# Five stages of a four-layer streaming encoder in another sequence, and one-column activations that load a table early

## What was changed

Five places of the program are put in another sequence, and `table(func)` writes one column of a small tile with the function that comes next, so that ScalarE's table for it is loaded before the wait ahead of the real instruction. The table is for Ln ahead of each norm, Gelu ahead of the v and u groups, and Silu and Sigmoid in the odd layers.

- Opening (layer 0, tiles 0 and 1): the squares and the norm of tile 1 go ahead of u of tile 0, with half of the squares between the copies of the pooling input; those of tile 2 go between the copies of tile 1; the extra tile's norm goes after the group gi = 2 (ahead of it were 1, 2 and 3); the gate weights have a semaphore of their own, `GWT`; the pooling state of layer 0 lies in `acc`.
- The even mixers' last tile: the feed-forward norm of tile 1 becomes `direct`, and its squares, eight matmuls and products go into the first feed-forward unit, with the mixer's output projection behind; that of tile 0 is summed one place earlier in the same tile.
- Layer 2's pooling of tile 0: all four groups are done by VectorE in the last unit of layer 1 (before, two).
- Odd tail: the last tile's second statistic is summed after the D projections of s = 24; its `normalise` and `silu` move to s = 25 and its half of the output projection (`w1`) to s = 26 to 29.
- Last unit: PSUM banks are shared out so that the final norm's sum has its own; the last four output chunks are done one after the other; the final products come one by one between the adds.

```diff
     def direct(l, which, j):
-        return which == "xe" or l == 0 and which == "mix" and j < 2 or which == "fin" and j in (0, NT - 1)
+        return which == "xe" or l % 2 == 0 and which == "ffn" and j == 1 or l == 0 and which == "mix" and j < 2 or which == "fin" and j in (0, NT - 1)
...
+    def w1_parts(s):
+        if 9 <= s < 25:
+            return [conv_tile(s - 9)]
+        return [(NT - 1, s - 26)] if 26 <= s < 30 else []
...
 # TensorE, even: v groups and the mixer's projections
-                if (l, j, gi) == (0, 0, 0):
+                if (l, j, gi) == (0, 0, 3):
                     norm(0, "xe", 0)
...
-            if late:
-                norm(l, "mix", 1)
+                if late and c % 2 == 1:
+                    for k in range(2 * c - 2, 2 * c + 2):
+                        norm_part(l, "mix", 1, k)
...
 # TensorE, odd
-                if s >= 8 and (s - 8) % 4 == 0 and (s - 8) // 4 < NT:
+                if s >= 8 and (s - 8) % 4 == 0 and (s - 8) // 4 < NT - 1:
                     ln_sum(l, "s2", (s - 8) // 4)
...
-                if 9 <= s < 29:
-                    jj, part = conv_tile(s - 9)
-                    w1(l, jj, range(2 * part, 2 * part + 2))
+                if s == 24:
+                    ln_sum(l, "s2", NT - 1)
                 if s >= 25:
                     jj, part = conv_tile(s - 25)
                     w2(l, jj, range(2 * part, 2 * part + 2))
+                for jj, part in w1_parts(s):
+                    w1(l, jj, range(2 * part, 2 * part + 2))
...
 # TensorE, ffn
+                        if (p, i) == (0, 0) and l % 2 == 0 and c >= 1:
+                            norm_part(l, "ffn", 1, c - 1)
...
+                        if last and o0 == 4:
+                            for o in range(4, KC):
+                                for k in range(KC):
+                                    ins = pe.matmul(PS(bs[o - 4], n), lhsT=RB(slot_of[(l, "2", p, k // 4)], k % 4, o), rhs=ACTB(k, n),
+                                                    start=(k == 0), stop=(k == KC - 1))
+                                ins.then_inc(*GRP.inc((l, "ff", p, "mm", j, o)))
+                            break
...
 # ScalarE
+        def table(func):
+            w.wait_ge(DMX, "eps")
+            if nt[0] > 0:
+                w.wait_ge(TBL, nt[0])
+            nt[0] += 1
+            act.activation(out=small[:, 61:62], in_=eps, func=func).then_inc(*TBL.inc(nt[0]))
...
+                if s == 24:
+                    ln_rstd(l, NT - 1)
+                if s == 25:
+                    for gg in range(2):
+                        silu(l, NT - 1, gg)
+                    tap0(l, j, g)
+                    for gg in range(2, 4):
+                        silu(l, NT - 1, gg)
...
+                    if (p, i) == (0, 0) and l % 2 == 0:
+                        rstd(l, "ffn", 1)
+                        squares(l, "ffn", 2)
...
 # VectorE, last unit of an odd layer; then the last unit of all
                         z_first(l + 1, 0)
+                        for g in (2, 3):
+                            wsum(l + 1, 0, g)
+                            pooled(l + 1, 0, g)
                     if last:
-                        for k in range(4, 8):
-                            norm_k(*nm, k)
-                        for k in range(0, 4):
+                        for k in range(4, KC):
                             norm_k(l, "fin", NT - 1, k)
-                    add_x(l, ("ff", p), j, range(4, KC))
+                            add_x(l, ("ff", p), j, range(k, k + 1))
+                    else:
+                        add_x(l, ("ff", p), j, range(4, KC))
```

More of the change, by code:

```diff
@@ L288, in RT, with SQH, sq_place @@
         return ws[:, 2112 + q * 512:2112 + q * 512 + n]
-    def SQH(q, n):
-        return sqh[:, q * 512:q * 512 + n]
+    def SQH(q, n, a=0):
+        return sqh[:, q * 512 + a:q * 512 + a + n]
+    def sq_place(which, k):
+        return 128 * (k // 4) if which == "xe" else 0
     def at_partitions(tensor, o, dims):
@@ L378, in build_program @@
     GM = cnt("gmask_landed", 16)
+    TBL = cnt("table_cell_written")
+    GWT = cnt("gate_weights_landed", 16)
     LNT = cnt("lntab_landed", 16)
@@ L470, in even_squares @@
             return [("mix", j + 1)]
-        if l > 0 and j == 0 and late:
+        if l > 0 and j == 1 and not late:
             return [("mix", 4)]
-        if j == 3 and late == (l == 0):
+        if j == (4 if l == 0 else 3) and not late:
             return [("ffn", 0)]
-        if j == 4 and not late:
-            return [("ffn", 1)]
         return []
@@ L529, in pe_prog, with newbank @@
         nh = [0]
+        fin_bank = [None]
         def set_pool(lst):
             pool[0], pool[1] = list(lst), 0
-        def newbank(key, count, reader):
+        def newbank(key, count, reader, own=None):
+            if own is not None:
+                take(own, count, reader)
+                bank[key] = own
+                return own
             b = pool[0][pool[1] % len(pool[0])]
@@ L618, in even @@
                 if (l, j) != (0, 1):
-                    for which, i in even_squares(l, j - 1, True):
-                        norm(l, which, i)
-                wout_even(l, j - 1, range(0, 4))
+                    wout_even(l, j - 1, range(0, 4))
             for g in range(4):
@@ L633, in even @@
             if j > 0:
-                wout_even(l, j - 1, range(4, 8))
-            if (l, j) == (0, 1):
-                norm(l, "mix", 2)
+                wout_even(l, j - 1, range(0 if (l, j) == (0, 1) else 4, 8))
+            if (l, j) in ((0, 1), (0, NT - 1)):
+                for which, i in even_squares(l, j, False):
+                    norm(l, which, i)
             for c in range(4):
                 proj(l, "U", j, c, OUT0[l], AEV, (l, "u", j, c))
-            if late:
-                norm(l, "mix", 1)
+                if late and c % 2 == 1:
+                    for k in range(2 * c - 2, 2 * c + 2):
+                        norm_part(l, "mix", 1, k)
             if late:
@@ L763, in ffn @@
                     c0, n = span(j, OUT0[l])
+                    last = (l, p, i) == (nlayers - 1, 3, NT - 1)
+                    if last:
+                        order = [(pool[1] + m) % 8 for m in range(8)]
+                        fin_bank[0] = order[7]
+                        set_pool(order[:7])
                     for c in range(8):
@@ L850, in square_k @@
             nh[0] += 1
-            if q in used:
+            if q in used and sq_place(which, k) == 0:
                 w.wait_ge(*used[q])
@@ L855, in square_k @@
                 w.wait_ge(count, key)
-            act.activation(out=SQH(q, n), in_=xs(k, c0, n), func=AF.Square).then_inc(*SQ.inc((l, which, j, k)))
+            act.activation(out=SQH(q, n, sq_place(which, k)), in_=xs(k, c0, n), func=AF.Square).then_inc(*SQ.inc((l, which, j, k)))
         def squares(l, which, j):
@@ L864, in rstd @@
             r = nrs_row(l, which, j)
+            if which != "xe" and (l, which, j) != (0, "mix", 0):
+                table(AF.Ln)
             w.wait_ge(GRP, sum_key(l, which, j))
@@ L931, in even @@
                 v_gelu(l, j)
[L932 to L936, removed]
-            for g in range(4):
+            if (l, j) != (0, 1):
+                for which, jj in even_squares(l, j, False):
+                    squares(l, which, jj)
+            for g in range(4):
+                if (l, j, g) == (0, 0, 2):
+                    for k in range(0, 4):
+                        square_k(l, "mix", 1, k)
+                if (l, j) == (0, 1) and g >= 2:
+                    for k in range(4 * g - 8, 4 * g - 4):
+                        square_k(l, "mix", 2, k)
                 zcopy(l, j, g)
+            if (l, j) == (0, 0):
+                for k in range(4, KC):
+                    square_k(l, "mix", 1, k)
+                rstd(l, "mix", 1)
             for which, jj in even_squares(l, j, False):
@@ L953, in even @@
                                func=AF.Gelu_apprx_tanh).then_inc(*AEV.inc((l, "u", j, c)))
[L954 to L957, removed]
+            if (l, j) != (0, 0):
+                for which, jj in even_squares(l, j, True):
+                    squares(l, which, jj)
             for g in range(4):
@@ L964, in even @@
                     w.wait_ge(MSK, (l, 1))
-                elif g == 1:
+                elif g == 1 and l > 0:
                     w.wait_ge(ZO, (l, 0))
@@ L990, in silu @@
             scale, bias = pt(C_CLG + i * 4 + g), pt(C_CLB + i * 4 + g)
+            if g == 0:
+                table(AF.Silu)
             w.wait_ge(DMX, (l, "nrm", j, g))
@@ L1021, in sig @@
             n = span(j, C0[l])[1]
+            if (j, g) == (0, 0) or (j, g) == (0, 3) or j > 0 and g < 2:
+                table(AF.Sigmoid)
             w.wait_ge(GRP, (l, "Cg", j, g))
@@ L1070, in odd @@
                     rstd(l, "mix", 3)
-                tail = (s - 8) // 4 if s >= 8 and (s - 8) % 4 == 0 and (s - 8) // 4 < NT else None
```

(62 more changed lines are left out.)

53 lines of the change are left out of this document (33 added, 20 removed).

## What the kernel has to compute

```python
for layer in range(4):
    i = layer // 2
    h = rms_norm(x, norm_mix_g[layer])
    if layer % 2 == 0: y, v_rows, pool_rows = even_mixer(h, ...)
    else:              y, c_rows, d_rows = odd_mixer(h, ...)
    x = x + y
    h = rms_norm(x, norm_ffn_g[layer])
    x = x + jnp.square(jax.nn.relu(h @ w_ff1[layer])) @ w_ff2[layer]   # 1024 -> 4096 -> 1024
y = rms_norm(x, final_norm_g)

def even_mixer(h, ...):
    z = h @ w_in                                   # u, v, pooling input
    a = gelu(z[..., :1024]); u = a[..., :512]
    v = layer_norm(a[..., 512:], g, b)
    ya = u * (per-head 128x128 masked matrix @ v + bias)
    yb = (pool means over 2, 4, 8, 16 frames - z_pool) @ pool_w * b_scale
    return concat([ya, yb]) @ w_out, v, last 15 pooling rows

def odd_mixer(h, ...):
    z = h @ w_in
    c = silu(layer_norm(causal_dwconv31(z0 * sigmoid(z1)) + bias))
    d = z2 * causal_dwconv3(z3 * z4)
    return concat([c, d]) @ w_out, last conv rows
```

## The kernel as it stood

| what | value |
|---|---|
| median time | 3080.14 us (lowest 3079.58) |
| profiled execution, its own time | 3082.29 us |
| its span (slowest core, core 4) | 3080.6 us (cores 3070.7 to 3080.6) |
| TensorE (PE) busy | 2947.7 us, 96% |
| VectorE (DVE) / ScalarE (ACT) / GpSimd (POOL) busy | 1738.9 / 970.8 / 570.6 us |
| mean granted TensorE clock | 0.987 of full speed |
| TensorE share of the chain that ended last | 81% |
| largest idle of TensorE ahead of one line's groups: L580 (projections) | 23.1 us |
| same, L570 (the direct sums of squares) | 17.9 us |

### Its profile

One profiled execution on the slowest core, in us unless ns is written; L12 is line 12 of the kernel. 1 busy time (PEld: TensorE's weight loads), 2 busy tenths in 40 slices (PEclk: granted clock), 3 DMA queues, 4 the chain that ended last, 5 costly groups with the idle time before them and its releaser, 6 DMA issues.

```text
span 3080.6 us, 45981 instructions; the slowest of 8 cores (3070.7 to 3080.6 us)
## 1 busy us (share of the span) xinstructions
PE 2947.7 (96%) x15643; PEld 1432.2 (46%) x15869; DVE 1738.9 (56%) x2684; ACT 970.8 (32%) x1830; POOL 570.6 (19%) x483
## 2 busy tenths in 40 slices
PE   6889999999889999999989999999999899999997
PEld 2434445444334545455444445455444445545444
DVE  5777533338556773334687874333565567533347
ACT  4443211123553431111343431111346434211123
POOL 2243100013321220000331320000332123000021
PEclk9999999999999999999999999999999999999999
DMA  9023214030551213023030323042035303213003
GB/s 230 8 41 50 34 22 57 1 55 16 116 99 28 41 17 55 14 43 55 7 65 1 60 31 55 1 57 45 11 78 103 62 15 56 39 17 55 15 14 123
DMA packets 117968, 145.75 MB, mean 47 GB/s; under 512 B 12208, under 2 KB 90944, under 8 KB 117488
## 3 DMA queue, kind: packets, MB, share of 16 engines
q0 software_dynamic: 79360, 107.21, 22.3%
q1 hardware_dynamic: 38384, 35.58, 4.3%
HBM read 205.41 MB, written 11.90 MB: 71 GB/s over the span
## 4 chain that ended last, share of the span: by engine, by line
PE 81%; DVE 8%; issue 5%; ACT 2%; POOL 2%; DMA 0%; SPq 0%; DVEq 0%; ACTq 0%; POOLq 0%
PE ps L793 31%; PE ps L769 30%; PE ps L580 11%; PE ps L670 3%; DVE h_sb L1202 2%; PE ps L691 2%; DVE ws L1609 2%; PE ps L609 2%; POOL acc L1710 2%; PE ps L681 1%; PE ps L707 1%; POOL accb L1710 1%; DVE x_sb L1214 1%; DVE x_sb L1183 0%; DVE small L1293 0%
## 5 line engine op out<-in xcount | busy, mean ns | idle before, releaser
L793 PE MATMUL ps<-ws,ring 128*128 128x512 bf16 (+5 forms) x5056 | 1031.5, 361 | 14.2 <-DVE ws L1609 5.0
L769 PE MATMUL ps<-h_sb,ring 128*128 128x512 bf16 (+5 forms) x5056 | 1029.5, 363 | 10.0 <-DVE ws L1397 4.6
L1214 DVE TENSOR_TENSOR x_sb<-ps,x_sb 128x512 f32<-128x512 f32 (+5 forms) x880 | 512.2, 639 | 620.2 <-PE ps L793 604.4
L1131 ACT ACTIVATE ws<-ps 128x512 f32<-128x512 f32 (+5 forms) x640 | 359.6, 562 | 1347.6 <-PE ps L769 1293.4
L769 PEld LDWEIGHTS ps<-h_sb,ring 128*128 128x128 bf16 x5120 | 502.4, 98 | 525.7 <-issue 10.8
L793 PEld LDWEIGHTS ps<-ws,ring 128*128 128x128 bf16 x5120 | 497.8, 98 | 533.3 <-issue 27.6
L1609 DVE TENSOR_TENSOR ws<-ws 128x512 bf16<-128x512 f32 (+3 forms) x624 | 473.7, 759 | 412.2 <-ACT ws L1131 412.0
L580 PE MATMUL ps<-h_sb,ring 128*128 128x512 bf16 (+7 forms) x2197 | 467.0, 367 | 23.1 <-DVE x_sb L1214 12.1
L580 PEld LDWEIGHTS ps<-h_sb,ring 128*128 128x128 bf16 x2240 | 219.2, 99 | 256.6 <-issue 40.9
L1202 DVE SCALAR_TENSOR_TENSOR h_sb<-x_sb,ptab_sb,nrs 128x512 bf16<-128x512 f32 (+6 forms) x328 | 307.0, 963 | 25.0 <-ACT nrs L873 24.8
L1710 POOL TENSOR_TENSOR acc<-acc,sqb 128x512 f32<-128x512 f32 (+5 forms) x215 | 286.8, 1334 | 123.9 <-ACT sqb L839 104.4
(11 more groups left out here) (162 smaller groups left out, 1246.5 us busy)
## 6 DMA issues: line engine op xcount, KB each, us to landing
ring<-w_ff POOLq DMA_DIRECT2D x64, 1024.0 KB, 11.4
ws<-ws SPq DMA_DIRECT2D x96, 135.0 KB, 2.8
ring<-w_in_odd POOLq DMA_DIRECT2D x10, 1024.0 KB, 12.6
ring<-w_in_even POOLq DMA_DIRECT2D x6, 1024.0 KB, 16.5
yT<-x_sb SPq DMA_DIRECT2D x6, 1024.0 KB, 4.2
ring<-w_out_even POOLq DMA_DIRECT2D x4, 1024.0 KB, 29.7
x_sb<-xin POOLq DMA_DIRECT2D x2, 2048.0 KB, 49.6
ring<-w_out_odd POOLq DMA_DIRECT2D x4, 1024.0 KB, 14.2
```

What stands on the lines that cost most here:

```text
L769: ins = pe.matmul(PS(b, n), lhsT=RA(s, k, c % 4), rhs=hs(k, c0, n), start=(k == 0), stop=(k == KC - 1))
L793: ins = pe.matmul(PS(bs[o - o0], n), lhsT=RB(s, k % 4, o), rhs=ACTB(k, n), start=(k == 0), stop=(k == KC - 1))
L1131: act.activation(out=RT(q, n), in_=PS(bank[(l, "1", p, j, c)], n), func=AF.Relu).then_inc(*AEV.inc((l, "relu", p, j, c)))
L1214: dve.tensor_tensor(out=xs(o, c0, n), in0=PS(bank[(l, *name, "mm", j, o)], n), in1=xs(o, c0, n), op=ALU.add).then_inc(*XUP.inc((l, *name, ...
```

## Expected

TensorE, busy 96% of the span with about 133 us idle, was taken to bound the kernel. Gains of about 43 us, less 8 us for new waits, left 35 us (1.1%): 3045 us, range 3024 to 3070 us.

## Timing with the edit

About level: a run takes 0.31% less time than it did.

The changed kernel takes 0.9969 of the time before, with a 95% interval of 0.9956 to 0.9983: about 10 us faster, within 2%. It took 3070.36 to 3072.01 us, against 3078.94 to 3081.25 us before. The forecast was 3045 us (3024 to 3070): right in sign, and more than three times too large.

The account below looks back on a forecast made before the run.

Parts of the forecast that it names:

- layer 2's pooling: Layer 2: TensorE waits 7.2 us for pooling on VectorE; with two more groups done earlier, 5 us gained.
- the last unit: After the last matmuls: some 13 us of adds, norms and store; staggered chunks save 3 us.
- opening: First 60 us: 25 us idle, some 13 of them the first load; earlier norms of extra tile and tile 1 may give 8.
- odd tail: Last tile of layers 1 and 3: most of TensorE's waits go, 16 us, and perhaps 6 us of clock.
- even mixers' last tile: 130 to 260 us, 12 us idle: direct norm gives 4 us per even layer, less 3 for 16 added matmuls: 5 us.
- One-column activations: Small writes added by the change: cost about 0.2 us each, mostly off the path.
- New waits: Reordered VectorE, busy in the mixers, may take 8 us back from the summed gain of about 43 us.
- counter-case: Mixers: VectorE and ScalarE hold banks longer, waits return elsewhere with a slower clock: 3090 us; no separate chance given.

## Looking back

### Why the prediction was wrong

The forecast was 3045 us, a gain of 35 us; measured was a gain of about 10 us. Its terms for layer 2's pooling and the last unit were about right. The opening's and the odd tail's were too large, the even mixers' last tile had the wrong sign, and the forecast failed above all on what the moves would do next.

**The main cause.** The changed kernel gains 37 us over its stages and gives 27 us back in three of them, each with a new wait made by a move of the change itself. Two of these places are the first feed-forward units of layers 0 and 2 (7.0 and 10.0 us longer; their second half waits for a PSUM bank), the third is tile 1 of layer 2 (9.7 us longer; TensorE waits for a sum of GpSimd). With the part on the even mixers' last tile undone, the kernel took 3061.36 us against 3070.36; with layer 2's norm of tile 4 alone put back, 3063.45 us.

- *Odd tail: forecast 22 us in both odd layers, the waits (16) and the clock beside them (6).* The mixers of layers 1 and 3 got 7.6 and 9.3 us shorter, 16.9 in all. With the odd tail alone undone the kernel took 3079.99 us, 9.6 us more, and the two mixers 10.2 us more. What failed is the step that most of the waits would go. The waits of 6.2 us for an add and 3.0 us for a sum are gone, but others took their places: up to 3.1 us put down to the weights of the D projections, and 2.5 us further on for a bank that ScalarE reads late, with 1.2 us behind it on most cores. In all the tails' waits fell by 8 us and not by 16. The term was 5 us too large for the whole mixers and 12 for the tail's own part.
- *One-column activations: forecast as costing about 0.2 us each and mostly off the path.* This step missed a gain. Without them the cores took 6.1 us more in the mean, 5.2 us of it in the odd mixers. The writes add no loads (65 in the trace after, 67 before); they move them. A table load takes 1.283 us, and without these writes it stands between a wait for TensorE and the function whose result the next engine needs. The Trainium skill, in "ScalarE: Activation LUTs", section "What ACT_TABLE_LOAD costs", gives about 1283 ns for the load itself, and the trace agrees: 62 loads, mean 1283 ns. The same passage adds a drain of about 1380 ns, and there the trace differs: a load that began 0.01 us behind an activation, at 236.30 us, was followed by the next activation at 237.60 us, so the switch cost 1.3 us in all. That ScalarE was busy only 32% said nothing about this: its wait and its load stood on TensorE's path.
- *Layer 2's pooling: forecast 5 us.* The 6.9 us wait went and tile 0 got 3.4 us shorter, close. But the forecast did not see that the change also moves the squares of tile 4's norm from behind tile 0 into tile 1. There GpSimd first has to finish a step for the v groups (the matmuls that make v), begins its seven adds at 1606.4 us and ends at 1617.1, and TensorE, which asks for the sum 7.7 us earlier, stands. With that norm back in tile 0 and all else kept, tile 1 took 37.5 us instead of 44.9, and the kernel 6.9 us less.
- *Opening: forecast 8 us.* Measured 5.0 us up to the v groups of tile 4. Mechanism right, size 3 us too large.
- *Even mixers' last tile: forecast a gain of 5 us net in both layers, with only the added matmuls as cost.* This step had the wrong sign. The last tiles won 4.9 and 3.2 us, but the first units lost 7.0 and 10.0. About 3 us per layer of it remain when the bank's wait is gone (units of 40.1 and 37.0 us against 37.4 and 33.7 before): the eight added matmuls and a 1 us wait for the Ln. The rest is one PSUM bank: tile 1's products, before spread one per activation, now stand in a block on VectorE ahead of the adds of the unit's first outputs, and the second half of the unit needs the bank of the first of these outputs, because the matmul that sums tile 2's squares has taken one in between. Putting the output projection's last four adds ahead of the block left the wait (3.2 us on core 6 in layer 0); putting, besides, that one matmul behind the second half removed it in both layers, made the units 40.1 and 37.0 us and the kernel 3059.43 us, 10.9 us less than the changed one. It is shown that the bank makes the wait. That the block's place ahead of the unit's own adds makes the bank late is read from the timeline and was not tried alone.
- *Last unit: forecast 3 us.* Measured 4.0 us.
- *New waits: 8 us were set aside for them.* The three longer stages lost 26.7 us; some 6 us of it are the added matmuls with the wait for the Ln, the rest new waits and slower matmuls behind them. The new waits in the odd tails come on top. The forecast's own counter-case, waits coming back elsewhere in the mixers with VectorE's new order, was the right mechanism, and it was priced as unlikely.

What stays open: the waits of 8.3 us for VectorE ahead of layer 0's first unit (4.6 us before) were not tried. On the same core TensorE arrives there 13.4 us earlier than before, at 212.9 us, and VectorE releases the bank only 9.7 us earlier, at 221.2. The repairs of layer 2's norm (6.9 us) and of the first units (10.9 us) were not run together, so whether they add up is not shown.

### What to carry to other kernels

An edit that moves work out of a wait has to be priced at both ends: for each moved piece, which engine runs it now, behind what, and who asks for its result. Here 8 us won in the last tiles cost 17 us in the units behind. Where banks are handed round in order, count who takes one: a single sum matmul between two halves shifted the second half onto the bank of an output that was read late, and putting the readers of the other banks first did not help. And a table load costs what it delays (here some 6 us in 3070): write one column with the next function ahead of the wait, even on an engine that is two thirds idle.

### What the runs showed of the hardware that was not expected

- VectorE's products `h_sb<-x_sb,ptab_sb,nrs` on 128x512 took 10.45 us for eight in the changed kernel, while GpSimd was adding (240.4 to 252.4 us), and 6.18 us for eight in the kernel with the adds put first, where they began at 251.8 us and only GpSimd's last add (251.5 to 252.8 us) was beside them. The same work is 1.7 times as long beside GpSimd. Over the whole span of core 6, the 95 products of this size with no GpSimd add beside them took 0.74 to 0.75 us each, and the 97 that overlapped one 1.54 us in the mean. The Trainium skill, in "SBUF — State Buffer", section "Who interferes with whom", says that a VectorE operation with two inputs in SBUF contends with GpSimd's reads; these products read two tiles from SBUF, and the trace agrees with 1.31 us per product against 0.77.
- After the 3.0 us wait of TensorE in layer 0's first unit the next 32 matmuls took 7.47 us instead of 5.79 on core 6, so the wait cost half as much again. The length of the wait alone does not decide this: after waits of 3.0 to 3.6 us five of the eight cores show it in layer 0 and three do not, and with the adds put first core 6 waited 3.24 us and then took 5.79 us. In layer 2 all eight show it. On core 6 the granted clock (the column after POOL) fell to 0.57 for the 4 us behind it, mostly the lower of its two levels, 1.2 GHz, with TensorE busy all the time, and was back at 2.4 GHz after. Windows of the changed kernel, core 6:

```profile
249.10:254.90 5.80, 5.80 (x33) 3.04 (x31) 5.80 (x7) 0.72 (x2) 4.82 (x4) 1.00 0.08 8
258.50:262.50 4.00, 4.00 (x14) 1.79 (x15) 1.32 (x3) 0.00 (x0) 0.00 (x0) 0.57 1.11 127
262.50:265.90 3.40, 3.40 (x21) 1.89 (x20) 0.38 (x1) 0.00 (x0) 0.00 (x0) 1.00 1.13 156
```
